# Prefix of a two-block transformer kernel: the second token block's values and gate after the first scores, value weights in the arena, other buffers for the modulation loads

**Profiler page.** One profiled execution on the slowest core, in us unless ns is written; L12 is line 12 of the kernel. 1 busy time (PEld: TensorE's weight loads), 2 busy tenths in 40 slices (PEclk: granted clock), 3 DMA queues, 4 the chain that ended last, 5 costly groups with the idle time before them and its releaser, 6 DMA issues.

```text
span 2103.1 us, 27278 instructions
## 1 busy us (share of the span) xinstructions
PE 1653.3 (79%) x10706; PEld 1372.5 (65%) x10706; DVE 1211.5 (58%) x3076; ACT 936.0 (45%) x1352; POOL 655.6 (31%) x629
## 2 busy tenths in 40 slices
PE   7987678756689786568987765767996888999998
PEld 5456557755558585456757655557884887688694
DVE  2898865767885556974556688554444334152212
ACT  2115644546555634554564445555653343243000
POOL 4943324334433323343333333542222221000000
PEclk9998888867889987789898767888997999999999
DMA  9959999999999999999999999999999999875975
GB/s 363 368 197 418 393 349 407 415 415 406 420 407 413 413 403 414 405 406 414 414 413 413 408 410 407 413 402 406 407 412 393 422 422 403 267 278 216 352 241 200
DMA packets 190447, 795.19 MB, mean 378 GB/s; under 512 B 14152, under 2 KB 32192, under 8 KB 121712
## 3 DMA queue, kind: packets, MB, share of 16 engines
q0 software_dynamic: 76144, 544.55, 63.2%
q1 hardware_dynamic: 113600, 248.26, 31.9%
q10 hardware_dynamic: 576, 0.66, 0.1%
HBM read 792.37 MB, written 1.05 MB: 377 GB/s over the span
## 4 chain that ended last, share of the span: by engine, by line
PE 42%; DMA 32%; DVE 16%; ACT 5%; issue 3%; POOL 2%; SPq 0%; DVEq 0%; ACTq 0%
PE bank L409 32%; DMA arena<-in_uv,eidx 22%; PE bank L719 9%; DVE arena L2316 6%; DMA ring<-in_peer_w_q 4%; DMA ring<-in_w_in_2r 4%; ACT arena L1581 2%; POOL arena L1566 2%; DMA ring<-in_w_out 2%; ACT L1581 1%; DVE arena L2100 1%; DVE y_tok L2242 1%; DVE y_tok L2238 1%; ACT mid_region L1581 0%; DVE y_tok L2278 0%
## 5 line engine op out<-in xcount | busy, mean ns | idle before, releaser
L1566 POOL DMA_INDIRECT arena<-in_uv,eidx x512 | 558.3, 1091 | 1072.6 <-PE bank L719 953.1
L719 PE MATMUL bank<-ident,arena 128*128 128x128 f32 x4096 | 642.1, 321 | 318.6 <-ACT arena L1581 318.6
L2316 DVE CUSTOM_DVE_ANT_0 arena<-arena,x_tok 128x1024 f32<-128x1024 f32 x512 | 619.5, 1224 | 410.0 <-DMA arena<-in_uv,eidx 406.2
L719 PEld LDWEIGHTS bank<-ident,arena 128*128 128x128 f32 x4096 | 568.1, 167 | 391.2 <-ACT arena L1581 378.0
L1581 ACT ACTIVATE arena<-arena,coef 128x1024 f32<-128x1024 f32 x512 | 559.6, 1141 | 99.6 <-DVE coef L2327 99.4
L409 PE MATMUL bank<-xT,ring 128*128 128x128 f32 (+3 forms) x3872 | 463.7, 287 | 46.0 <-DMA ring<-in_peer_w_q 19.9
L409 PEld LDWEIGHTS bank<-xT,ring 128*128 128x128 f32 (+2 forms) x3872 | 445.8, 193 | 62.2 <-DMA ring<-in_peer_w_q 20.7
L1581 ACT ACTIVATE glu<-dots 128x2 f32<-128x2 f32 x256 | 51.9, 203 | 556.0 <-DVE dots L2316 554.2
L409 PE MATMUL bank<-ring,xT 128*128 128x512 f32 (+3 forms) x384 | 157.3, 562 | 10.7 <-DMA ring<-in_w_in_2r 7.9
L1581 ACT ACT_TABLE_LOAD x123 | 157.8, 1283 | 3.0 <-PEq L2922 0.8
L409 PE MATMUL bank<-ring,mid_region 128*128 128x512 f32 (+2 forms) x424 | 124.8, 457 | 17.1 <-DMA ring<-in_w_out 16.0
(11 more groups left out here) (293 smaller groups left out, 1163.5 us busy)
## 6 DMA issues: line engine op xcount, KB each, us to landing
ring<-in_w_in_2r SPq DMA_DIRECT2D x16, 2048.0 KB, 24.3
ring<-in_peer_w_q SPq DMA_DIRECT2D x14, 2048.0 KB, 28.9
ring<-in_w_ffn_down SPq DMA_DIRECT2D x10, 2048.0 KB, 8.2
arena<-in_w_ada SPq DMA_DIRECT2D x9, 2048.0 KB, 15.8
ring<-in_ple_w_gate SPq DMA_DIRECT2D x8, 2048.0 KB, 28.1
ring<-in_a_w_in SPq DMA_DIRECT2D x6, 2048.0 KB, 20.6
ring<-in_w_ffn_gate SPq DMA_DIRECT2D x8, 1408.0 KB, 11.5
ring<-in_w_ffn_up SPq DMA_DIRECT2D x8, 1408.0 KB, 11.3
```

The source lines that it names most:

```text
L719: ins = nc.tensor.matmul(bank(f"pe{l}_{tb}_{c // 4}")[:, (c % 4) * P:(c % 4 + 1) * P], gath[:, s, D + c * P:D + (c + 1) * P], ident[:, :], ...
L1566: pool.indirect_dma_start(gath[:, i % SLOTS, :], None, a["uv"], bass.IndirectOffsetOnAxis(ap=eidx[:, tb, i:i + 1], axis=0)).then_inc(sem(f ...
L2316: v.tensor_tensor_reduce(out=gath[:, s, 0:D], in0=gath[:, s, 0:D], in1=xt[:, tb, :], scale=1.0, scalar=0.0, op0=ALU.mult, op1=ALU.add, acc ...
```

**Timings so far.**

- three runs, us: 2109.72, 2103.06, 2108.65; median 2108.65
- profiled execution's own time, us: 2104.82
- span of the profile, us: 2103.1
- mean granted TensorE clock: 0.878 of full speed
- PE / DVE / ACT / POOL busy: 79% / 58% / 45% / 31%
- expert rows, queue q0: 544.55 MB, 63.2% of the DMA engines' span
- other loads, queue q1: 248.26 MB, 31.9%

**Computes.**

```python
# mLSTM mixer, per head: q, k, v and gates from one projection
proj = x @ w_in                       # q, k, v, gi, gf, og
qk   = einsum('bhtd,bhsd->bhts', q, k) * w          # w from gi, gf: decays, causal
h    = (qk @ v + ...) / max(abs(den), exp(-m))
out  = sigmoid(og) * layer_norm(h) * hn_g           # then @ a_w_out
x    = layer_norm(ALPHA * x + mix)
# PEER: scores against two key sets, top 16 per head, gather of rows u and v
q = (x @ w_q); s = q @ sub_keys; top-k; out = sum(gate * gelu(u[idx] @ x) * v[idx])
# modulation of the second block, from c alone
mod = silu(c) @ w_ada + b_ada
```

**Change tried.** It touches the prefix and slot 0. Values: `v_0_0` goes ahead of the first scores, `v_0_1` behind them, and `v_1_0` and `v_1_1` behind the early PEER scores; their weights come into `far` buffers 1 and 2, and the gathers of the first three groups wait until the last readers of the arena are done. The eviction of block 1's gate goes behind the first choice. Modulation: blocks 1 and 2 come into ring slots, two parts go ahead of the mLSTM decay bounds on VectorE, and the seventh block is done on TensorE alone in slot 0 (`ada_direct`). GpSimd issues its first two quarters ahead of its wait for the gates. `gi` and `gf` share one bank. The residual's statistics are taken half by half.

```diff
+ADA_LAST = 0
+ARENA_HOLDERS = (f"ada{ADA_FAR[1]}", "v_1_0", "v_1_1")
...
+        def ada_ring(j):
+            rec = load_slot(rows(a["w_ada_2"][0], j * 512, 512), KC, 512)
...
+        def ada_direct(j, rec):
+            w, _ = taken(rec)
+            pe.wait_ge(sem("silu_c"), 1)
+            o = open_(f"ada{j}")
+            for k in range(KC):
+                ins = mm(o[:, :], scT[:, k:k + 1].broadcast_to([P, P]), w[:, k, :], k == 0, k == KC - 1)
+            close(ins, f"ada{j}")
+            last_use(rec, f"ada{j}")
+        def value_w(half):
+            aux(far[1 + half], rows(win, A_V + half * 512, 512), f"v_loaded{half}")
...
-        ahead["v0"] = load_slot(rows(win, A_V, 512), KC, 512)
-        featT("gi", w, xT, slice(0, H), KC, m=H)
-        featT("gf", w, xT, slice(H, 2 * H), KC, m=H)
-        ahead["v1"] = load_slot(rows(win, A_V + 512, 512), KC, 512)
-        for i in (1, 2):
-            ada_far(i, ADA_COLS[i])
+        ada_ring(ADA_COLS[1])
+        o = open_("gates")
...
+        ada_ring(ADA_COLS[2])
+        value_w(0)
...
                 if nm == "k" and ch == 1:
                     ada_sum(ADA_COLS[0])
                     ada_far(0, ADA_COLS[3], ADA_COLS[0])
+                    value_w(1)
+                    ahead["og0"] = load_slot(rows(win, A_O, 512), KC, 512)
...
+        ada_sum(ADA_COLS[1])
+        ahead["og1"] = load_slot(rows(win, A_O + 512, 512), KC, 512)
+        out_w = {0: load_slot(rows(a["a_w_out"][0], 0, 512), KC, 512)}
...
+        values(0, 0)
...
-        for half in range(2):
-            w, rec = taken(ahead[f"v{half}"])
-            for tb in range(TB):
-                tok(f"v_{tb}_{half}", xT, w, cols(tb), 512, KC)
-                if tb != half:
-                    ada_sum(ADA_COLS[1 + half])
-                    ada_far(1 + half, ADA_FAR[half], ADA_COLS[1 + half])
-            last_use(rec, f"v_1_{half}")
-            out_w[half] = load_slot(rows(a["a_w_out"][0], half * 512, 512), KC, 512)
+        ada_sum(ADA_COLS[2])
+        values(0, 1)
...
         gated(0, 0)
+        ada_sum(ADA_COLS[3])
+        ada_far(0, ADA_FAR[0], ADA_COLS[3])
+        out_w[1] = load_slot(rows(a["a_w_out"][0], 512, 512), KC, 512)
+        aux(lnp[:, :, :], a["lnp"][0, 0], "lnp")
         gated(0, 1)
-        ada_sum(ADA_COLS[3])
-        ada_far(0, ADA_FAR[2], ADA_COLS[3])
         gated(1, 0, range(0, 4))
         turn_heads(0)
         gated(1, 0, range(4, 8))
+        pq_first = load_slot(rows(a["peer_w_q"][0], 0, 512), KC, 512)
         out0(0, 0)
+        ada_sum(ADA_FAR[0])
+        ada_far(0, ADA_FAR[1], ADA_FAR[0])
         out0(0, 1)
-        aux(lnp[:, :, :], a["lnp"][0, 0], "lnp")
-        ada_sum(ADA_FAR[0])
         gated(1, 1)
...
-            if h == 0:
-                ada_sum(ADA_FAR[2])
+            if h == 1:
+                ada_sum(ADA_FAR[1])
...
+        ada_last = load_slot(rows(a["w_ada_2"][0], ADA_FAR[2] * 512, 512), KC, 512)
+        for half in range(2):
+            values(1, half)
...
         def first_slots():
             for i in range(FIRST_SLOTS):
+                if i == ADA_LAST:
+                    ada_direct(ADA_FAR[2], ada_last)
...
+        pool.wait_ge(sem("silu_c"), 1)
+        ada_quarter(0)
+        ada_quarter(1)
         pool.wait_ge(sem("gates"), 1)
...
+                if r == 0 and k < len(ARENA_HOLDERS):
+                    b, n = place[ARENA_HOLDERS[k]]
+                    pool.wait_ge(bank_full[b], n + 1)
...
+        values(1, 0)
+        gate_exp(0)
+        values(1, 1)
         for half in range(2):
             evac(f"og_1_{half}", A["og"][1][:, half * 4:half * 4 + 4, :], split(4), fn=ACT.Sigmoid)
-        gate_exp(0)
...
         ada_part(ADA_COLS[0])
+        ada_part(ADA_COLS[1])
+        ada_column(ADA_COLS[0])
+        ada_part(ADA_COLS[2])
+        ada_column(ADA_COLS[1])
         moved(dve, "acol")
...
-        for j in ADA_COLS[1:4]:
-            ada_part(j)
-        for j in ADA_COLS[1:3]:
-            ada_column(j)
+        ada_part(ADA_COLS[3])
+        ada_column(ADA_COLS[2])
...
         m_norm(0)
+        ada_part(ADA_FAR[0])
         ada_column(ADA_COLS[3])
-        for j in ADA_FAR[0:2]:
-            ada_part(j)
...
         ada_column(ADA_FAR[0])
-        ada_part(ADA_FAR[2])
-        ada_column(ADA_FAR[1])
+        ada_part(ADA_FAR[1])
...
-        ada_column(ADA_FAR[2])
+        ada_column(ADA_FAR[1])
...
             for i in range(FIRST_SLOTS):
+                if i == ADA_LAST + 5:
+                    ada_column(ADA_FAR[2])
```

More of the change, by code:

```diff
@@ L255, in free @@
         ins.then_inc(bank_free[place[name][0]], 1)
-    ada_order, ada_at = [], {}
+    ada_order, ada_at, ada_rec = [], {}, {}
     loads = []
@@ L452, in ada_far @@
             ada_at[j] = (far[i], sem(f"ada_far{j}"), 16)
+        def ada_ring(j):
+            rec = load_slot(rows(a["w_ada_2"][0], j * 512, 512), KC, 512)
+            s = rec["slot"]
+            ada_order.append(j)
+            ada_at[j] = (ring[:, s, :].rearrange("p (k n) -> p k n", k=KC), slot_loaded[s], rec["loaded"])
+            ada_rec[j] = rec
+        def ada_direct(j, rec):
[8 more added lines that the diff above has]
+            aux(far[1 + half], rows(win, A_V + half * 512, 512), f"v_loaded{half}")
         def ada_late(i, j):
@@ L464, in ada_sum @@
             close(mm(o[:, :], ones[:, :], w[:, KC - 1, :]), f"ada{j}")
+            if j in ada_rec:
+                last_use(ada_rec[j], f"ada{j}")
         def rows_first(r, i):
@@ L533, in _ @@
         ada_far(0, ADA_COLS[0])
-        ahead["v0"] = load_slot(rows(win, A_V, 512), KC, 512)
-        featT("gi", w, xT, slice(0, H), KC, m=H)
-        featT("gf", w, xT, slice(H, 2 * H), KC, m=H)
-        last_use(rec, "gf")
-        ahead["v1"] = load_slot(rows(win, A_V + 512, 512), KC, 512)
-        for i in (1, 2):
-            ada_far(i, ADA_COLS[i])
+        ada_ring(ADA_COLS[1])
+        o = open_("gates")
+        for k in range(KC):
+            for e in range(2):
+                ins = mm(o[32 * e:32 * e + H, 0:T], w[:, k, e * H:(e + 1) * H], xT[:, k, :], k == 0, k == KC - 1)
+        close(ins, "gates")
+        last_use(rec, "gates")
+        ada_ring(ADA_COLS[2])
+        value_w(0)
         pe.wait_ge(sem("consts"), 1)
@@ L548, in _ @@
                     ada_far(0, ADA_COLS[3], ADA_COLS[0])
+                    value_w(1)
+                    ahead["og0"] = load_slot(rows(win, A_O, 512), KC, 512)
             last_use(rec, f"{nm}3")
-            ahead[f"og{x}"] = load_slot(rows(win, A_O + x * 512, 512), KC, 512)
+        ada_sum(ADA_COLS[1])
+        ahead["og1"] = load_slot(rows(win, A_O + 512, 512), KC, 512)
+        out_w = {0: load_slot(rows(a["a_w_out"][0], 0, 512), KC, 512)}
         pe.wait_ge(sem("gates"), 1)
@@ L581, in turn_heads @@
                 close(ins, f"hT_{tb}_{g}")
-        out_w = {}
         def out0(tb, half):
@@ L599, in _, with values @@
         close(mm(o[:, 0:KC], ln_rows[96:96 + KC, :], ident[96:96 + KC, 96:96 + KC]), "gcol")
+        def values(tb, half):
+            if tb == 0:
+                pe.wait_ge(sem(f"v_loaded{half}"), 16)
+            tok(f"v_{tb}_{half}", xT, far[1 + half], cols(tb), 512, KC)
+        values(0, 0)
         for ch in range(4):
@@ L625, in _ @@
             m_out(0, g, lambda h, s: A["tm0"][:, h % 2, h // 2, :])
-        ow = [taken(ahead[f"og{half}"]) for half in range(2)]
         def gated(tb, half, ks=range(KC)):
             nm = f"og_{tb}_{half}"
-            tok(nm, xT, ow[half][0], cols(tb), 512, KC, ks=ks)
+            w, rec = taken(ahead[f"og{half}"])
+            tok(nm, xT, w, cols(tb), 512, KC, ks=ks)
             if tb == 1:
@@ L634, in gated @@
                 if ks[-1] == KC - 1:
-                    last_use(ow[half][1], nm)
+                    last_use(rec, nm)
         gated(0, 0)
+        ada_sum(ADA_COLS[3])
+        ada_far(0, ADA_FAR[0], ADA_COLS[3])
+        out_w[1] = load_slot(rows(a["a_w_out"][0], 512, 512), KC, 512)
+        aux(lnp[:, :, :], a["lnp"][0, 0], "lnp")
         gated(0, 1)
-        ada_sum(ADA_COLS[3])
-        ada_far(0, ADA_FAR[2], ADA_COLS[3])
         gated(1, 0, range(0, 4))
@@ L643, in _ @@
         gated(1, 0, range(4, 8))
+        pq_first = load_slot(rows(a["peer_w_q"][0], 0, 512), KC, 512)
         out0(0, 0)
+        ada_sum(ADA_FAR[0])
+        ada_far(0, ADA_FAR[1], ADA_FAR[0])
         out0(0, 1)
-        aux(lnp[:, :, :], a["lnp"][0, 0], "lnp")
-        ada_sum(ADA_FAR[0])
         gated(1, 1)
+        keys = load_slot(a["keysT"][0].unsqueeze(1), 1, 2048)
         key_w = {}
@@ L680, in _ @@
         transposes("xT1", xt, KC, 0, x_ready[0], X_MIX)
-        ada_sum(ADA_FAR[1])
         await_T("xT1", 0)
-        w, rec = take(rows(a["peer_w_q"][0], 0, 512), KC, 512)
-        keys = load_slot(a["keysT"][0].unsqueeze(1), 1, 2048)
+        w, rec = taken(pq_first)
         for h in range(UH):
@@ L1498, in _ @@
             pool.dma_start(dst, src).then_inc(sem("small"), 16)
-        pool.wait_ge(sem("silu_c"), 1)
```

(28 more changed lines are left out.)

**After the run.** Run time stayed within half a per cent, up by 0.41%.

| | before | after |
|---|---|---|
| median, 8 runs each, us | 2105.93 | 2113.11 |
| lowest to highest, us | 2103.06 to 2109.72 | 2111.15 to 2121.6 |
| ratio, 95% interval | | 1.0041 (1.0029 to 1.0053) |
| span of the profile, us | 2103.1 | 2111.4 |
| mean granted TensorE clock | 0.878 | 0.879 |

The account below looks back on a forecast made before the run. The prediction took TensorE to set the prefix's order and full DMA engines to bound the rows after it; 3 us at slot 0 plus 8 us of gather lead, less 1 to 2 us to VectorE, gave 2099 us, within 2086 to 2110.

Parts of the forecast that it names:

- TensorE sets the order in the prefix: Ahead of the first gather, TensorE runs without a gap from 51.7 to 130 us and sets the order.
- two value products of 7 us and a wait of 4 us go from there: Between first scores and `m_out`: 14 us of values leave, another fills a 3.95 us wait; `m_out` begins near 66 us.
- The 17 us of the forecast: End of the prefix: the first choice and the first gathers come about 17 us earlier, near 132 us.
- the values and the direct product, 21 us, fill the idle time ahead of slot 0: TensorE before slot 0: 14 us of values and 7 us of direct modulation; slot 0 begins only 3 us earlier.
- The step that failed: From the first row on: DMA engines stay full at some 415 GB/s, so most of an 8 us lead is kept.
- the opening premise: Ahead of the first gather: VectorE, the loads and GpSimd's sums keep up beside TensorE.
- The term of 8 us: First rows: all eight row buffers are full where about half had landed, a lead of 8 us, mostly kept.
- The other side: First window: VectorE, not DMA, paces; 3 us lost to table loads and evictions; near 2112 us; slower by over 0.3%: 0.14.
- forecast gain of some 10 us: Whole kernel: 3 + 8 = 11 us earlier, less 1 to 2 us to VectorE, giving 2099 us.

Follow-up runs that it names:

- the run with 25.3 us: Changed kernel with the seventh modulation block's load kept, its ring slot given on at landing, the direct product on other weights; 2113.27 us, ratio 1.0032.

**Why the prediction was wrong.**

Forecast was 2099 us, faster; measured were 2113.11 us after against 2105.93 us before, a ratio of 1.0041 (1.0029 to 1.0053).

The main cause of the loss is a load that the forecast did not follow. Weights come in through a ring of four buffers. The change gives the only one that comes free at the end of the prefix to the seventh modulation block (2 MB of weights), for its direct product on TensorE ahead of slot 0, the first of the pieces of block 1's work that come before the gathered rows. The PEER query weights that slots 1 and 2 need use the same ring buffer, so they are asked for at 151.75 us (141.48 us before), when GpSimd has issued the eight gathers that the row buffers have room for, and take 14.9 us to land (8.1 us before). TensorE, which worked without a break there before, waits 13.29 us; the eight row buffers stay full meanwhile, the DMA engines fall to a share of 0.24 between 170 and 180 us, and the ninth gather is issued 14.6 us later than before, although the first came 11.7 us earlier. Variants show that this is the cause. With the seventh block's load left out, its product kept on other weights, the wait was gone and the kernel took 2101.57 us (0.9974 of before, 0.9961 to 0.9987). With that load kept, its slot given on at landing and the gathers held back until the query weights were there, it took 2103.72 us (0.9980, 0.9966 to 0.9995); without the holding back, 2113.27 us (1.0032, 1.0017 to 1.0047), with a wait of 10.60 us for the query weights. And in the kernel before, the query weights asked for 8 us later, and nothing else changed, cost 20.3 us (2128.17 for 2107.88 us).

Point by point:

- That TensorE sets the order in the prefix, and that two value products of 7 us and a wait of 4 us go from there: right in kind. But `m_out`, the product with the values, came at 73.77 us, not near 66 us, and the first gather at 137.45 us, not near 132 us. TensorE has new waits there, 5.53 us for the first modulation part and 1.88 us for the second half of the value weights. VectorE starts that part at 30.42 us, after 10.48 us of waiting for its block (23.69 us before): the first two quarters of another block, which GpSimd loads for itself, are now issued at 8.94 us in place of 25.77 us and share the DMA engines with it. The 17 us of the forecast were 11.7 us. Whether the quarters did this was not tried apart.
- That the values and the direct product, 21 us, fill the idle time ahead of slot 0: right. Slot 0 began at 151.65 us, forecast 146.5 us, the 5 us being those lost in the prefix. The first row's dot product, forecast for 158.5 us, began at 161.16 us (161.75 us before).
- The step that failed: "From there the page shows the DMA engines full at some 415 GB/s, so most of that lead of 8 us stays", and with it the opening premise that "VectorE, the loads and GpSimd's sums keep up beside it", which put the loads at nothing. The forecast took it that slot 1 follows slot 0 as before. It counted the lengths of the products on TensorE's list, but not when their weights could be asked for. The eight buffers did fill early, the last gather of the eight being issued at 149.36 us, and then the DMA engines ran dry (a share of 0.58 from 160 to 170 us and 0.24 from 170 to 180 us, 1.01 and 1.02 before), for a buffer is given back only when TensorE has summed its rows, and TensorE waited 13.29 us.
- The term of 8 us was wrong even without that wait. With the seventh block's load left out, the first gather came 12.7 us ahead of the kernel before and the ninth 0.6 us behind it, with a DMA share of 0.60 from 160 to 170 us and 0.76 from 170 to 180 us: eight buffers can be filled early, but the ninth gather comes when TensorE gives the first one back, and that was no earlier. Of the lead, 4.6 us were there again at the 17th gather and 7.2 us at the 57th, and 1.8 us at the last.
- The other side, as forecast, was VectorE as the pace of the first window and table loads beside the first rows, near 2112 us. The number came close by luck, for the reason was another one: VectorE waited for TensorE in this stretch (11.12 us for slot 0's bounds, 14.30 us at the next place). The first of these waits is in the two faster variants as well (11.10 us in both), so it is the second that goes with the loss.

Without the late load part of the forecast gain of some 10 us is there: 6.3 us by the medians with the seventh block's load left out (2101.57 for 2107.88 us), and 4.7 us with all loads kept and the gathers held back (2103.72 for 2108.42 us). The change as a whole is thus a small gain and one late load that costs more. Where the gain comes from is not shown: with the gathers held back, the first came only 1.1 us earlier than in the kernel before and the ninth 2.1 us later, so there it is not their early start. How much of the 14.6 us at the ninth gather is made up later (10.5 us are left at the 17th, 8.3 us at the end of the span) was read, not explained.

**What to carry to other kernels.**

When a load takes a buffer slot, ask which load is next in line for that slot, when it will now be asked for, and what the DMA engines will be doing then. Work that starts a saturating stream earlier can take the quiet time from a load that used to run ahead of it; here, with the direct product on other weights, it paid to let one 2 MB load land first and start the stream 13.6 us later (2103.72 for 2113.27 us). An early start is worth no more than the buffers that it fills, until the engine that empties them starts earlier too. A product moved into an engine's idle time is free only if its operands, too, come out of idle slots and idle queues.

**What the runs showed of the hardware.**

The 2 MB load of slot 1's query weights on the sync queue took 8.0 to 9.6 us when it ran ahead of the gathers, beside the first of them or in a gap between them (five runs), and 14.9 to 26.2 us when the gathers, issued by GpSimd on another queue, ran beside it: 25.3 us when issued 1.2 us after the first gather, 26.2 us when issued 1.7 us after it, and 14.9 us when all eight gathers had been issued before. In the run with 25.3 us the DMA engines moved 411 to 426 GB/s from 140 to 160 us, and the load, a fifth of those bytes, landed at 160.9 us, when the rate fell; so it finished almost last. The gathers lost as well: the median of the first eight from issue to landing was 12.7 us in that run and 9.6 us with the seventh block's load left out. The Trainium skill, "DMA: Bandwidth & Descriptors", section "Queues, rings and completion order", says that each DMA engine takes turns between the queues that have work, a packet at a time. The trace agrees in kind, both streams slowing each other; how the turns are shared out is shown by no run here.
